# GpSimd takes the rest of every sixth weight unit in a two-layer streaming encoder on eight cores

## The diff under test

From unit 72 (the ninth of the first feed-forward net) to unit 234, every sixth unit, 28 in all, has its `wl` formed by GpSimd's `tensor_tensor` instead of VectorE's, with a semaphore of its own. `rest_split` gives TensorE and the loads the right semaphore and count for a unit. GpSimd's small operations are put in order between these; the mask of the spatial weights waits for two units fewer.

```diff
+POOL_RESTS = tuple(range(U_FFN0 + 8, UNITS - 4, 6))
+
 def rest_split(S, u):
-    return S["w_lo"], u + 1
+    if u in POOL_RESTS:
+        return S["w_lo_pool"], POOL_RESTS.index(u) + 1
+    return S["w_lo"], u + 1 - sum(v < u for v in POOL_RESTS)
...
+    def weights(first, end):
+        for u in POOL_RESTS:
+            if first <= u < end:
+                pool.wait_ge(S["w_hi"], u + 1)
+                pool.tensor_tensor(m.wl[:, u % SLOTS], m.wraw[slot_of(u)], m.wh[:, u % SLOTS], ALU.subtract
+                                   ).then_inc(S["w_lo_pool"], 1)
+
     invert_deviation(0)
 
-    pool.wait_ge(S["unit_done"], U_FFN0 + 8)
+    pool.wait_ge(S["unit_done"], U_FFN0 + 6)
     pool.wait_ge(S["ws_in"], 16)
     pool.affine_select(out=m.wst[:, :, :], in_=m.wst[:, :, :], ...).then_inc(S["ws_masked"], 1)
+    weights(U_FFN0, U_V - 1)
     invert_deviation(1)
+    weights(U_V - 1, U_U + 2)
     pool.wait_ge(S["v_shifted"], 1)
     pool.tensor_tensor(m.vrstd[:, :], m.dev[:, :], m.minus_half[:, :], ALU.pow).then_inc(S["v_rstd"], 1)
+    weights(U_U + 2, U_U + 14)
     pool.wait_ge(S["v_ready"], 4)
     pool.dma_start(A["v_rows"], m.v[OWN - TS:OWN, :]).then_inc(S["v_out"], 16)
+    weights(U_U + 14, U_FFN1)
     invert_deviation(2)
+    weights(U_FFN1, UNITS)
     invert_deviation(3)
...
     def weight_lo(u):
+        if u in POOL_RESTS:
+            return
         dve.wait_ge(S["w_hi"], u + 1)
         tt(m.wl[:, u % SLOTS], m.wraw[slot_of(u)], m.wh[:, u % SLOTS], ALU.subtract).then_inc(S["w_lo"], 1)
```

More of the change, by code:

```diff
@@ L70 @@
 E_PRE, E_TOK, E_OWN, E_RUN, E_N = 0, 1, 1 + NCH, 2 + NCH, 3 + NCH
+POOL_RESTS = tuple(range(U_FFN0 + 8, UNITS - 4, 6))
 def rest_split(S, u):
-    return S["w_lo"], u + 1
+    if u in POOL_RESTS:
+        return S["w_lo_pool"], POOL_RESTS.index(u) + 1
+    return S["w_lo"], u + 1 - sum(v < u for v in POOL_RESTS)
 class Semaphores:
     NAMES = """x_in0 x_in1 x_in2 x_in3 x_in4 x_in5 x_in6 x_in7 x_hi x_lo wdt_in wdt_hi wdt_lo
-        params_in heads_in h0_in0 h0_in1 first_hi first_lo w_hi w_lo unit_done half_done consts ws_in ws_masked
+        params_in heads_in h0_in0 h0_in1 first_hi first_lo w_hi w_lo w_lo_pool unit_done half_done consts ws_in ws_masked
         rows_in rows_split rows_ready tokcols_in norm_gain norm_shift v_gain v_shift
```

## The program it belongs to

```python
def chunk_mlp_mixer(x, w_in, b_in, ln_g, ln_b, w_s, b_s, w_out):
    h = jax.nn.gelu(x @ w_in + b_in)
    u, v = h[..., :CM_WIDTH], h[..., CM_WIDTH:]
    v = layer_norm(v, ln_g, ln_b)
    ...
    s = jnp.einsum('gts,bnsgc->bntgc', ws, vb) + ...
    return (u * s.reshape(b, L, CM_WIDTH)) @ w_out, v

def sq_relu_ffn(x, w1, w2):
    return jnp.square(jax.nn.relu(x @ w1)) @ w2

def run_trunk(x, ...):
    for i in range(DEPTH):
        ...  # ssd_mixer for layer 0, chunk_mlp_mixer for layer 1
        x = layer_norm(DN_ALPHA * x + mix, ln1_g[i], ln1_b[i])
        x = layer_norm(DN_ALPHA * x + sq_relu_ffn(x, ffn_w1[i], ffn_w2[i]), ln2_g[i], ln2_b[i])
```

## Where the time went without the edit

| What | Value |
|---|---|
| Time, median of 3 runs | 536.09 us (535.58 to 536.26) |
| Profiled execution: its own time | 537.24 us |
| Its span on the slowest core | 535.2 us |
| Spans of the 8 cores | 532.6 to 535.2 us |
| Mean granted TensorE clock of the cores | 0.996 to 0.999 |
| Busy: TensorE (PE) / VectorE (DVE) | 520.2 us (97%) / 468.9 us (88%) |
| Busy: ScalarE (ACT) / GpSimd (POOL) | 372.6 us (70%) / 101.6 us (19%) |
| `wl` on VectorE (L1088), all units | 183 at 1231 ns and 56 at 1220 ns |
| GpSimd between 280 and 340 us | no busy time |

### One profiled run, no edit

The page is one execution under the profiler, slowest core; times in us unless marked ns, Lnnn a source line. Parts: engine busy times, 40 slices in busy tenths (PEclk is TensorE's granted clock), DMA queues, the critical chain, the costliest instruction groups (busy, mean ns, idle before and its releaser), DMA issues.

```text
span 535.2 us, 7417 instructions; the slowest of 8 cores (532.6 to 535.2 us)
## 1 busy us (share of the span) xinstructions
PE 520.2 (97%) x2576; PEld 434.6 (81%) x2576; DVE 468.9 (88%) x666; ACT 372.6 (70%) x493; POOL 101.6 (19%) x144
## 2 busy tenths in 40 slices
PE   7999999999999999999999999999999999999995
PEld 6778889898989898877788888878778878888884
DVE  3598969797979797999999898989999999989895
ACT  5495656565656565776499888839767739888880
POOL 1074743434343434220010000000100000000000
PEclk9999999999999999999999999999999999999999
DMA  7799833444343443189999999999999999999941
GB/s 231 225 318 328 312 120 106 150 101 155 106 150 130 129 131 126 50 242 315 339 340 307 337 346 321 337 335 327 327 342 326 323 346 337 319 338 345 313 182 39
DMA packets 38468, 133.18 MB, mean 249 GB/s; under 512 B 5232, under 2 KB 5488, under 8 KB 38368
## 3 DMA queue, kind: packets, MB, share of 16 engines
q1 hardware_dynamic: 37552, 130.04, 74.4%
q0 software_dynamic: 880, 2.67, 1.7%
HBM read 130.55 MB, written 2.15 MB: 248 GB/s over the span
## 4 chain that ended last, share of the span: by engine, by line
PE 77%; DVE 15%; DMA 3%; SPq 2%; issue 2%; POOL 1%; ACT 0%; DVEq 0%; ACTq 0%; POOLq 0%
PE ps L551 41%; PE ps L480 19%; DVE wl L1088 8%; PE ps L533 3%; DMA mask<-mask 3%; PE ps L517 2%; PE ps L680 2%; DVE acc L1132 2%; PE ps L773 1%; PE ps L743 1%; PE ps L657 1%; PE ps L693 1%; POOL mv L395 1%; SPq L290 1%; PE ps L831 1%
## 5 line engine op out<-in xcount | busy, mean ns | idle before, releaser
L1088 DVE TENSOR_TENSOR wl<-wraw,wh 128x1024 fp32r<-128x1024 f32 x183 | 218.5, 1231 | 7.6 <-ACT wh L884 4.4
L884 ACT ACTIVATE wh<-wraw 128x1024 fp32r<-128x1024 f32 x183 | 188.9, 1063 | 27.2 <-PE ps L551 25.9
L480 PE MATMUL ps<-xs,wh 128*128 128x512 f32 x384 | 94.2, 394 | 0.5 <-DVE xs L1099 0.5
L480 PEld LDWEIGHTS ps<-xs,wh 128*128 128x128 f32 x384 | 70.8, 188 | 16.4 <-DVE xs L1099 1.4
L1088 DVE TENSOR_TENSOR wl<-wider,wh 128x1024 fp32r<-128x1024 f32 x56 | 66.0, 1220 | 3.9 <-ACT wh L884 2.2
L1132 DVE SCALAR_TENSOR_TENSOR acc<-raw,conv_w,acc 128x512 f32<-128x512 f32 (+1 forms) x96 | 62.9, 655 | 3.0 <-ACT acc L914 0.4
L884 ACT ACTIVATE wh<-wider 128x1024 fp32r<-128x1024 f32 x56 | 57.0, 1063 | 10.4 <-PE ps L551 10.4
L551 PE MATMUL ps<-wl,kh 128*128 128x512 f32 x192 | 61.7, 392 | 1.8 <-DVE wl L1088 1.8
L551 PE MATMUL ps<-wh,kh 128*128 128x512 f32 x192 | 62.0, 393 | 0.0
L551 PE MATMUL ps<-wh,kl 128*128 128x512 f32 x192 | 61.3, 389 | 0.0
L551 PE MATMUL ps<-wh,nh 128*128 128x512 f32 x192 | 60.2, 397 | 0.6 <-ACT nh L1019 0.6
(11 more groups left out here) (170 smaller groups left out, 661.8 us busy)
## 6 DMA issues: line engine op xcount, KB each, us to landing
wraw<-wstream SPq DMA_DIRECT2D x184, 512.0 KB, 18.1
wider<-wstream SPq DMA_DIRECT2D x56, 512.0 KB, 18.7
xr<-x SPq DMA_DIRECT2D x8, 256.0 KB, 7.7
h<-ssm_in POOLq DMA_DIRECT2D x8, 128.0 KB, 4.1
out_ssm_out<-hf POOLq DMA_DIRECT2D x8, 128.0 KB, 4.8
xtok<-x_tok SPq DMA_DIRECT2D x1, 512.0 KB, 6.3
wst<-w_spatial SPq DMA_DIRECT2D x1, 512.0 KB, 12.3
out_v_rows<-v POOLq DMA_DIRECT2D x1, 512.0 KB, 7.9
```

Source lines behind the costliest of these rows:

```text
L480: return mm(m.ps[:, b, :], w[:, s, k * P:(k + 1) * P], x[:, k, :], start=first, stop=last)
L884: f(m.wh[:, u % SLOTS], m.wraw[slot_of(u)], ACT.Copy).then_inc(S["w_hi"], 1)
L1088: tt(m.wl[:, u % SLOTS], m.wraw[slot_of(u)], m.wh[:, u % SLOTS], ALU.subtract).then_inc(S["w_lo"], 1)
```

## On the chip

New time over old: 1.0175, so slower.

The kernel with the change takes 545.4 us (before, in the same comparison: 535.99 us), 1.0175 times as long, with a 95% interval of 1.0156 to 1.0193. It is slower by 9.4 us; 3.5 us had been forecast. The profiled execution took 545.17 us with a span of 543.2 us on core 7, against 537.24 and 535.2 us.

What follows compares the result with a forecast made beforehand. The prediction took TensorE to set the pace in both feed-forward nets, with VectorE on the chain at v and u. Some 3 us of net stalls and +0.5 us there gave 536.1 + 3.5 = 539.6 us, range 533.5 to 549.

Steps and rivals of the forecast that it cites:

- The hold: One GpSimd subtraction of a 1024-element unit holds VectorE for 2.2 us, 1.05 us more than VectorE saves.
- The feed-forward nets: Both feed-forward nets: VectorE loses 2.8 of 3.05 us spare per 22.65 us; TensorE stalls 0.3 us each, some 3 us.
- The v and u stretch: Four moved units at v and u: +4.2 us if all held, -4.6 if GpSimd ran beside other work; near +0.5.
- Fewer instructions on VectorE gain nothing in the nets: Both feed-forward nets: TensorE sets the pace, 22.65 us per 16 units and 8 transposes, so relieving VectorE gains nothing.
- the prediction's other case: GpSimd mostly runs beside VectorE work it doesn't hold up; nets keep pace, v stretch gains up to 4.6 us.

## Review

### Why the prediction had the direction right and the size wrong

The measured time, 545.4 us, lies in the stated range of 533.5 to 549 us, but that range held both signs; the forecast rise was 3.5 us and the measured one 9.4 us. The main cause, stated outright: GpSimd and VectorE exclude each other while both subtract two SBUF tensors. One GpSimd subtraction of 1024 elements holds VectorE for up to 2.2 us, 1.2 us on average, and spares it 1.145 us, so VectorE falls back by up to 1.05 us for one; where it has no lead over TensorE, just behind a LayerNorm or in the v and u units, TensorE stands still for it or for GpSimd. With the weight rests of the 28 units left out and only GpSimd's subtractions kept, on tiles that nothing waits for in time, the kernel took 1.017 times as long as before; the change itself takes 1.0175 times as long. With half-length subtractions the loss was gone, and with plain writes of zeros of 1.9 us in their place the kernel was as fast as with an idle GpSimd.

- **The hold (right, as the longest one).** The prediction read it from one row of the kernel before, a three-element operation of VectorE that took 1.25 us beside a GpSimd subtraction of 512 elements, and estimated 2.2 us for 1024. Measured: VectorE's longest subtraction is 3424 ns where the median is 1212, so 2.2 us; with 512 elements 2320 against 1220, so 1.1 us. But the prediction took 2.2 us for every unit, and over the 28 the mean durations give 1.2 us: where VectorE was pausing anyway, or came late in GpSimd's operation, it was held for less (2.56 us in place of 1.2 beside the first moved unit of v). The Trainium skill ("SBUF — State Buffer", Who interferes with whom) states that a VectorE instruction with two SBUF inputs contends with a GpSimd instruction that reads SBUF and not with one that only writes it; the trace agrees, since beside 955 ns writes by GpSimd VectorE's subtractions stayed at a median of 1225 ns.
- **The feed-forward nets (the step that failed, by its size and place).** The prediction made an average budget: 3.05 us of VectorE's time to spare in 22.65 us, 2.8 us of it lost, hence stalls of 0.3 us in each such period, 3 us in all (128 units make eight periods, so 2.4 us by its own figure). Measured: no stall at all in the steady part, 21.78 + 0.87 us per 16 units exactly as before, and 3.79 us in the first dozen units of the first net, 2.27 us in those of the second, 0.78 us before the LayerNorm between: 6.84 us. The spare time is not spread evenly. In the middle of a net VectorE waits for ScalarE and the hold falls into these waits (behind 240 us 17.2 us in 24 such waits after the change, 4.9 us in 15 before); behind a LayerNorm it runs back to back to catch up, and there the hold goes to TensorE. Windows of the kernel before show it, early and late in the first net (start and end, length in us, busy us and instructions of PE, PEld, DVE, ACT, POOL, granted clock, DMA share, GB/s):

```profile
280.00:300.00 20.00, 20.00 (x90) 16.57 (x89) 19.26 (x19) 17.44 (x20) 0.00 (x0) 1.00 1.00 313
320.00:340.00 20.00, 20.00 (x98) 16.73 (x97) 17.34 (x17) 17.58 (x23) 0.00 (x0) 1.00 0.99 323
```

VectorE is busy for 19.26 of 20 us early and 17.34 of 20 us late: 0.74 us to spare, and then 2.66. With only the eight units near the starts moved, the loss was the whole of it (1.0183).

- **The v and u stretch (mis-sized).** The prediction put it at +0.5 us, between +4.2 and -4.6. Measured: +2.10 us on core 7. What it left out is that VectorE can also shut GpSimd out: a GpSimd subtraction took 7.75 us, since VectorE ran six of its own without a pause, and TensorE stood 1.29 us for it. It also left out that GpSimd, held by nobody, takes 2.38 us for what VectorE does in 1.2: TensorE stood 1.10 us for that at the first moved unit of v.
- **TensorE's clock (not foreseen, no term of the sum).** After the first wait, 1.89 us, the granted clock fell on four cores, to 0.55 and 0.59 for 4 us on core 7, and 26 matmuls took 7.80 us there and 6.19 us on a core that kept its clock: 1.6 us, which counts because the time is that of the slowest core.
- **The sum.** TensorE's waits of 5.4 us for GpSimd and 1.0 us for VectorE, 0.8 us from a late LayerNorm and 1.6 us of clock make 8.8 us; a wait of 0.5 us at the scaling of v, which the kernel before has, is gone, so some 8.3 of the 8.94 us on core 7 are accounted for. In the first wait, 1.89 us, GpSimd's own order has a part: it was with the mask of the spatial weights until 1.8 us after the unit's input was ready. No run moved the mask, so this part has no size; with GpSimd's subtractions on spare tiles and the mask in the same place the stretch lost as much without such a wait (2.36 us, against 3.79 less 1.6 us of clock).
- **Fewer instructions on VectorE gain nothing in the nets (right).** Leaving the 28 subtractions out altogether, on either engine, gave 0.996 of the time before, 2.3 us, of which 1.8 us lie in the gating MLP by the chains of waits of both kernels. Even a free helper would have brought only that, so the prediction's other case, 532 us, was out of reach.

### What to carry to other kernels

Before work moves from VectorE to GpSimd, look for a row in which a tiny VectorE operation with two SBUF inputs lasts until the GpSimd operation beside it ends: that row shows the hold. Here GpSimd's subtractions cost time with holds of up to 2.2 us, and none against the kernel before with holds of up to 1.1 us, where VectorE is spared 1.145 us. Judge the rest by place and not by a mean over the stage: find the stretches in which the engine runs back to back to catch up, because what is added there is lost at once, and what was added elsewhere here was free. A single stall of TensorE can cost nearly its length twice over where the clock falls behind it (here 1.89 us and 1.6 us).

### What the runs showed of the hardware that had not been expected

- VectorE can shut GpSimd out for a whole run of instructions, not only for the one under way: six subtractions back to back (6.89 us each time) held a GpSimd subtraction that takes 2.4 us otherwise to 7.75 us and, in the run with twenty units moved, to 6.73 us. At other places GpSimd came in after one instruction of VectorE (3.3 us in all). What decides between the two was not tried.
- A GpSimd operation with one SBUF input of 1024 elements, the mask of the spatial weights, held VectorE too: one of its subtractions took 2121 ns beside it in the kernel before, where the median is 1219.
- The same stall of 1.9 us, on all eight cores of one execution, lowered the granted clock on four of them (the 26 matmuls behind it took 7.80 to 7.84 us) and left it at 1.00 on the other four (6.19 to 6.24 us).
